# GDN sample states: two stacked f32r updates for eight fp32 ones, and the next head's state products between units of dense products

**Profile.** The page is one execution under the profiler, slowest core; times in us unless marked ns, Lnnn a source line. Parts: engine busy times, 40 slices in busy tenths (PEclk is TensorE's granted clock), DMA queues, the critical chain, the costliest instruction groups (busy, mean ns, idle before and its releaser), DMA issues.

```text
span 3136.8 us, 61267 instructions
## 1 busy us (share of the span) xinstructions
PE 3033.2 (97%) x24880; PEld 2937.7 (94%) x24880; DVE 1669.0 (53%) x2170; ACT 1182.1 (38%) x1582; POOL 111.8 (4%) x178
## 2 busy tenths in 40 slices
PE   8999999999999999999989999998999999999998
PEld 7999999999999989889988998878989999999998
DVE  5455445444454756556766556457455454455443
ACT  4333333333332633222263224345353333333333
POOL 1000000000200000001100001001000000000001
PEclk9999999999999999999999989989999999999999
DMA  5555556555454533234552336467545655555553
GB/s 168 168 164 161 173 155 167 168 168 167 142 155 146 163 108 105 86 108 128 184 174 86 100 112 200 127 200 262 168 133 167 168 166 168 155 162 168 168 170 113
DMA packets 598890, 482.49 MB, mean 154 GB/s; under 512 B 29010, under 2 KB 543549, under 8 KB 598365
## 3 DMA queue, kind: packets, MB, share of 16 engines
q1 hardware_dynamic: 575760, 428.45, 46.6%
q0 software_dynamic: 8592, 33.16, 3.4%
q10 hardware_dynamic: 14368, 18.43, 1.7%
HBM read 451.82 MB, written 28.10 MB: 153 GB/s over the span
## 4 chain that ended last, share of the span: by engine, by line
PE 85%; DVE 8%; ACT 4%; issue 2%; DMA 1%; ACTq 0%; DVEq 0%; SPq 0%; POOLq 0%
PE ps L395 25%; PE ps L397 24%; PE ps L396 24%; PE ps L1130 2%; DVE lo L762 2%; ACT hi L562 1%; PE ps L1125 1%; DMA raw<-in_w_branch 1%; PE ps L554 0%; DVE cvA L2094 0%; PE ps L1991 0%; PE ps L2387 0%; PE ps L1976 0%; DMA out_gdn_s<-s0A 0%; PE ps L1327 0%
## 5 line engine op out<-in xcount | busy, mean ns | idle before, releaser
L395 PE MATMUL ps<-xh,hi 128*128 128x288 f32 x4800 | 1451.0, 302 | 33.9 <-DVE lo L762 9.7
L396 PE MATMUL ps<-xl,hi 128*128 128x288 f32 x4800 | 1426.5, 297 | 0.0
L397 PE MATMUL ps<-xh,lo 128*128 128x288 f32 x4800 | 1425.7, 297 | 0.0
L762 DVE TENSOR_TENSOR lo<-raw,hi 128x1024 fp32r<-128x1024 f32 (+1 forms) x820 | 974.5, 1212 | 547.8 <-ACT hi L562 541.0
L562 ACT ACTIVATE hi<-raw 128x1024 fp32r<-128x1024 f32 (+1 forms) x820 | 832.3, 1042 | 825.4 <-PE ps L397 768.2
L395 PEld LDWEIGHTS ps<-xh,hi 128*128 128x128 f32 x4800 | 912.2, 190 | 54.9 <-issue 14.4
L396 PEld LDWEIGHTS ps<-xl,hi 128*128 128x128 f32 x4800 | 912.4, 190 | 1.2
L397 PEld LDWEIGHTS ps<-xh,lo 128*128 128x128 f32 x4800 | 912.6, 190 | 0.0
L397 PE MATMUL ps<-hidh,lo 128*128 128x288 f32 x1376 | 405.6, 295 | 0.0
L396 PE MATMUL ps<-hidl,hi 128*128 128x288 f32 x1376 | 405.1, 294 | 0.0
L395 PE MATMUL ps<-hidh,hi 128*128 128x288 f32 x1376 | 404.9, 294 | 0.0
(11 more groups left out here) (692 smaller groups left out, 1982.1 us busy)
## 6 DMA issues: line engine op xcount, KB each, us to landing
raw<-in_w_ff_up SPq DMA_DIRECT2D x688, 256.0 KB, 4.1
raw<-in_w_in SPq DMA_DIRECT2D x448, 256.0 KB, 3.0
raw<-in_w_ff_down SPq DMA_DIRECT2D x344, 256.0 KB, 3.5
raw<-in_w_out SPq DMA_DIRECT2D x64, 256.0 KB, 3.1
raw<-in_w_branch SPq DMA_DIRECT2D x48, 256.0 KB, 3.2
gatesD<-kept ACTq DMA_DIRECT2D x24, 288.0 KB, 3.9
gates<-gatesD POOLq DMA_DIRECT2D x8, 864.0 KB, 8.0
raw<-in_w_branch SPq DMA_DIRECT2D x48, 128.0 KB, 3.8
```

The costliest lines, as they stand in the source:

```text
L395: pe.matmul(out, w, rh, start=start, stop=False)
L396: pe.matmul(out, w, rl, start=False, stop=False)
L397: return pe.matmul(out, wl, rh, start=False, stop=stop)
L762: dve.tensor_tensor(lo[:, q, 0:wide], raw[:, q, 0:wide], hi[:, q, 0:wide].bitcast(F32), SUB).then_inc(lo_ready[q], 1)
```

**Old kernel.**

| what | value |
|---|---|
| time before, median of 3 runs | 3144.92 us (3142.92 to 3155.37) |
| the profiled execution: its time | 3138.52 us |
| the profiled execution: its span | 3136.8 us |
| PE busy | 3033.2 us, 97% of the span |
| DVE busy | 1669.0 us, 53% |
| ACT busy | 1182.1 us, 38% |
| mean granted clock of PE over the span | 0.98 |

**Reference program.**

```python
def step(s, xs):
    u_b, wk, at, qd, kd, gl = xs
    u = u_b - jnp.einsum('bhck,bhkv->bhcv', wk, s)
    o = jnp.einsum('bhck,bhkv->bhcv', qd, s) + jnp.einsum('bhij,bhjv->bhiv', at, u)
    s = gl[..., None, None] * s + jnp.einsum('bhck,bhcv->bhkv', kd, u)
    return s, o
```

**Modification.**

- Keys of the sample block are turned into three row groups (0 to 31, 32 to 63, 64 to 95) by plain matmuls with the identity in place of one transpose; the same line serves the prompt blocks, with one group. The decays `gc` and `gd` are made on the same 96 rows.
- A stacked key tile `kdS` in f32r is made once: rows 0 to 63 hold the rounded keys, rows 64 to 95 the rest of the rounding.
- u is stacked likewise: `zS` holds u, its rest after rounding, and u again; one transpose turns all to 96 rows, and DVE writes `um`, masked by sequence, in f32r (instead of the masked keys `kdm`). Two matmuls of 512 columns over 96 rows make the eight updates.
- `u_b` is no longer made beforehand: a product of `vb` and the solved triangle opens the accumulation of each head's deltas, and `zb` goes away for the samples.
- The next head's eight state products are split 2, 3, 3, with one unit behind the second and one behind the fifth. Of five units in a head, three now stand ahead of the updates and two behind them.

The core of the diff:

```diff
-                    mm = pe.transpose(cell(2, h, n, P), k_, ident[:, :])
+                    for rows in stacks(n):
+                        mm = pe.matmul(ps[rows, 4 + h // 4, h % 4 * P:h % 4 * P + P], k_, ident[:, :], start=True, stop=True)
...
-                    for u in blocks(n):
+                    for u in blocks(n) if n == P else ():
                         mm = pe.matmul(ps[u, 2 + h // 4, h % 4 * P:h % 4 * P + P], t["tt"][u, h, :], t["vb"][u, h, :], start=True, stop=True)
...
-                    def deltas(h):
+                    def deltas(h, pauses):
+                        pe.matmul(pairs(ps[:, 4, 0:64])[:, :, 0, :], t["vb"][0:32, h, :], seqs(t["tt"][0:32, h, :]),
+                                  start=True, stop=False, skip_group_check=True)
                         pe.wait_ge(sem(f"A_s0_{h % 3}"), 16 * (h // 3 + 1))
...
+                            if pauses and k in (1, 4):
+                                weave(1)
...
-                        e.mark(pe.transpose(ps[0:32, 5, 0:P], t["zT"][:, :], ident[:, :]), "ss_zt")
+                        e.mark(pe.transpose(ps[0:96, 5, 0:P], t["zS"][:, :, :].rearrange("p c t -> p (c t)"), ident[:, :]), "ss_zt")
...
-                        for k in range(NSEQ):
-                            mm = pe.matmul(psf[:, k * P:(k + 1) * P], t["kdm"][:, k, :], t["z"][0:32, h, :], start=True, stop=True)
+                        for k in range(2):
+                            mm = pe.matmul(ps[:, k, :].rearrange("p (b v) -> p b v", v=P), t["kdS"][0:96, h, :],
+                                           t["um"][:, 4 * k:4 * k + 4, :], start=True, stop=True)
...
+                    e.link(dve.tensor_copy(t["kdS"][rows, :, :], t["kd"][rows, :, :]))
+                    last = slice(64, 96)
+                    e.link(dve.tensor_tensor(t["kdS"][last, :, :], t["kd"][last, :, :], t["kdS"][last, :, :].bitcast(F32), SUB))
...
-                        e.mark(dve.tensor_copy(seqs(t["zT"][:, :]), pairs(ps[:, 4, 0:64])[:, :, 0, :]), "ss_zT_kept")
+                        made = pairs(ps[:, 4, 0:64])[:, :, 0, :]
+                        e.link(dve.tensor_copy(seqs(t["zh"][:, :]), made))
+                        for k in (0, 2):
+                            e.link(dve.tensor_copy(seqs(t["zS"][:, k, :]), made))
+                        e.mark(dve.tensor_tensor(t["zS"][:, 1, :], t["zS"][:, 0, :], t["zh"][:, :].bitcast(F32), SUB), "ss_zT_kept")
...
-                        e.mark(dve.tensor_tensor(t["z"][0:32, h, :], ps[0:32, 5, 0:P], t["zb"][0:32, h, :], ADD), "ss_z_kept")
+                        e.link(dve.tensor_tensor(t["um"][:, :, :], bc(ps[0:96, 5, 0:P], 1, NSEQ), bc(seqmask96, 2, P), MUL))
+                        e.mark(dve.tensor_copy(t["z"][0:32, h, :], ps[0:32, 5, 0:P]), "ss_z_kept")
```

More of the change, by code:

```diff
@@ L1100, in mask6, with stacked, stacks @@
             return ap.unsqueeze(1).unsqueeze(1).to_broadcast([P, 2, 3, CL])
+        def stacked(n):
+            return slice(0, n if n == P else 3 * n)
+        def stacks(n):
+            return [slice(0, n)] if n == P else [slice(n * k, n * k + n) for k in range(3)]
         def parity(r, par, n, m):
@@ L1837, in maps_A @@
                 t["s0", 2] = spent("s0A2", [P, NSEQ, P])
-                t["kdm"] = m("kdmA", [32, NSEQ, P])
-                t["zT"] = m("zTA", [P, 32])
+                t["kdS"] = Map(y_at, y_a)("kdSA", [P, 6, P], F32R)
+                t["um"] = m("umA", [3 * 32, NSEQ, P], F32R)
+                t["zS"] = m("zSA", [P, 3, 32])
+                t["zh"] = m("zhA", [P, 32], F32R)
                 t["wr"] = m("wrA", [P, 6, 2 * 32])
@@ L1921, in pe_mixA @@
                 e.need("A_g")
-                pe.matmul(ps[0:n, 1, 0:6], m["ui"][:, :], t["g"][0:n, :], start=True, stop=True)
-                pe.matmul(ps[0:n, 1, 8:14], m["same"][:, :], t["g"][0:n, :], start=True, stop=True)
+                for rows in stacks(n):
+                    pe.matmul(ps[rows, 1, 0:6], m["ui"][:, :], t["g"][0:n, :], start=True, stop=True)
+                    pe.matmul(ps[rows, 1, 8:14], m["same"][:, :], t["g"][0:n, :], start=True, stop=True)
                 for h in range(6):
@@ L1975, in deltas @@
                             u = slice(2 * TS * k, 2 * TS * k + 2 * TS)
-                            mm = pe.matmul(ps[:, 4, u], t["s0", h % 3][:, k, :], t["wr"][:, h, u], start=True, stop=True)
+                            mm = pe.matmul(ps[:, 4, u], t["s0", h % 3][:, k, :], t["wr"][:, h, u], start=False, stop=k == NSEQ - 1,
+                                           skip_group_check=True)
+                            if pauses and k in (1, 4):
+                                weave(1)
                         e.mark(mm, "ss_z")
-                    deltas(0)
+                    deltas(0, False)
                     for h in range(6):
@@ L2135, in dve_mixA @@
                 e.need("A_gc")
[L2136 to L2137 removed]
+                rows = stacked(n)
+                e.link(dve.tensor_copy(t["gc"][rows, :], ps[rows, 1, 0:6]))
+                e.link(dve.tensor_tensor(t["gd"][rows, :], ps[rows, 1, 8:14], t["gc"][rows, :], SUB))
                 for u in blocks(n):
```

24 lines of the change are left out of this document (10 added, 14 removed).

**Outcome.** Run time stayed within half a per cent, up by 0.27%.

The changed kernel takes 3152.1 us (median of 14 runs, 3145.5 to 3160.1); the kernel before, run beside it, 3144.4 (14 runs, 3137.6 to 3156.3). The ratio is 1.0027, with a 95% interval of 1.0015 to 1.0039: slower by 0.3%, which the interval tells from no change, but too little to count by the bound of 0.5% that the prediction set. The forecast was 3145 within 3135 to 3154. The time lies in the range, yet 7 us above the likeliest case and past that case's own 3150, close to the rival *states decide*. So the sum has to be looked at term by term.

What follows compares the result with a forecast made beforehand. PE was taken as full in the sample heads, with 9.7 us lost to half speed. Terms +1.4 + 2.4 - 2.5 + 1.1 - 2.7 + 1.4 + 0.8 - 1.5 = +0.4 on 3144.92 gave 3145 us, range 3135 to 3154.

Steps and rivals of the forecast that it cites:

- the likeliest case: Whole kernel: the forecast itself, median 3145 us, within 3140 to 3150, chance 0.62.
- states decide: Rival, state transfers: a store or load slower by 1 to 2 us, three times, +4 to +6, 3150 us; chance 0.13.
- f: State buffers in the heads: PE waits 2.8 us for states in place of 1.4, +1.4 us, 0 to 3.5.
- g: End of the loop: the wait for the squares behind the last store grows by +0.8 us, up to 1.5.
- h: Clock: first slow stretch gone, long one shorter, short one longer; sum -1.5 us, from -9.7 to +5.
- b: Samples' keys: 18 matmuls replace six transposes, plus decays and DVE's work on kdS; +2.4 us, 0.4 to 4.1.
- a: Prompt blocks' keys: twelve one-pass transposes become two-pass fp32 matmuls, +1.4 us, lower end 0.5.
- c: End of the solve: six matmuls of one kind stay of twelve alternating ones, -2.5 us.
- d: First deltas: new u_b product +0.4 and more DVE operations +0.7, sum +1.1 us, 0.5 to 1.3.
- e: Sample heads: cheaper updates, partly lost to waits for DVE; heads 8.05 us, head 2 7.4; sum -2.7 us.
- clock kept: Rival, clock: spreading shrinks the second and third slow stretches to one short one, clock term -8, 3138.5 us; chance 0.20.
- No cheaper updates: Rival, heads: the two updates take 1 us instead of 0.44, +3.4 us, inside the forecast's range; no separate chance given.

Runs made afterwards that it cites:

- e5: Kernel before with only the spreading of each next head's state products (2, 3, 3), fp32 updates kept: 3157.3 us, ratio 1.0039.
- e1: Changed kernel with six state buffers instead of three, so no load waits for a store: 3140.4 us, ratio 0.999.
- e7: Changed kernel with six state buffers and the squares released after the third state store instead of the last: 3135.0 us, ratio 0.9974.
- e11: Changed kernel with six buffers, early squares, prompts' transposes back, DVE's addition before the split, first deltas spread, four dense units moved into heads: 3126.2 us, ratio 0.9946.
- e6: Changed kernel with six state buffers, the first head's state products also spread among dense units: 3142.9 us, ratio 1.0.
- e12: Kernel before with six state buffers, early squares and four dense units moved into heads 0 to 3: 3135.3 us, ratio 0.9975.
- e2: Changed kernel with the spreading alone undone, each head's eight state products in one piece: 3148.2 us, ratio 1.0013.
- e3: Changed kernel with DVE's splitting of weights moved behind the addition and the new state in every head: 3145.6 us, ratio 1.0007.

**Why the prediction was right, and where its steps were not.**

The result, no change that counts, was forecast for the right reason: the cheaper updates are given back. But three terms that give it back (f, g and h) were too small, and one (b) too large. That the number came within 7 us owes something to luck: with b at its measured size the sum would have been 2.2 us lower, and further off.

- *a, turned keys of the prompts*: +1.4 forecast, +1.9 measured (4.63 less 3.67, twice). A second pass of 128 columns cost 0.16, not 0.12.
- *b, turned keys of the samples*: +2.4 forecast with ends of 0.4 and 4.1; measured +0.2 (2.19 less 2.57, plus 0.03 and 0.54), outside them. The products of this place take 2.19 us in place of 2.57 (rows above), so 18 turning products cost less than the six transposes. The decays cost 0.03; their 0.5 did not follow from the row that it named either, as eight of its twelve passes would be 1.0. A wait of 0.54 us for DVE is new in the solve, where `kdS` now stands ahead on DVE. The price per pass was read from products in two column halves; in three groups of 32 rows it is far lower. The page "TensorE: Matmul & The Clock Gate" of the Trainium skill, Part 3, gives 2.38 times for three column tiles, which the prediction turned into an estimate of 1.8 us. The four other passes of a head take 0.24 by the rows of before, so of the 2.19 us some 0.75 are left for the turning (an estimate): the trace is below the page's estimate too.
- *c, end of the solve*: -2.5 forecast. The six matmuls left (1857.14 to 1858.59) take 1.45 us where the twelve took 3.99: -2.5.
- *d, first deltas*: +1.1 forecast. From their first product (1861.98) to the transpose 3.47 us in place of 2.43: +1.0; DVE's wait is 1.19 as against 0.58.
- *e, heads*: 8.05 and 7.4 forecast, 8.04 and 7.41 measured, with the wait of 0.46 for the addition where it was put. This step was right to 0.02 us. By the rows four heads give 0.22, head 2 gives 0.86 and the last head, up to its wait for the squares, 1.26 (10.18 us against 11.44): -3.0. But the last part is no gain while PE then waits for the stores (g).
- *f, states*: +1.4 forecast (a wait of 2.8), +3.05 measured (4.45). New state, store, PE's arrival (10.3 us behind the updates) were right; the load was taken at 4.64 and took 6.31, beside a store which the quicker head 2 had brought forward, a store of gates and two loads of weights. That is the mis-sized term: its 1.67 us are all that the wait is too long by. *States decide* named a longer load and put it down to the weights, which are part of it.
- *g, squares*: +0.8 forecast, up to 1.5; measured +2.4 (4.16 less 1.78). Its own parts, 0.8 and 0.3, make 1.1, not 0.8; and the step failed at the cover: it counted one unit less and overlooked that a store, 5.0 us here, outlasts the 4.2 us between the last two new states, so that two stores in a row end behind the cover.
- *h, clock*: -1.5 forecast, from -9.7 to +5. Half speed before cost 9.8: 1.7 at the solve (half of 3.4), 6.3 in the first head (14.52 less 8.26), 1.8 in the fourth. After: 5.4 (13.40 less 8.05), 5.1 (13.1 less 8.05), 0.4 in head 4, which begins at half speed (8.48 less 8.05), and 2.7 at the squares (5.51 less 2.80). So +3.8. The stretch at the solve went as forecast; the long one stayed at 13.7 us where 10 was taken; the short one became 13.7 behind a wait three times as long; and one at the squares, for which the sum had nothing, is new. What sets the length of a stretch stays open: in e5 13.7 us stand behind a wait of 1.95.

Measured, without e: 1.9 + 0.2 - 2.5 + 1.0 + 3.05 + 2.4 + 3.8 = 9.85; the 7.1 of the two places leave some -2.8 for e, forecast as -2.7. Against the +0.4 of the forecast, f, g and h were too small by 1.65, 1.6 and 5.3 and b too large by 2.2. Of the signs named in advance the two waits fell outside: 4.45 us for states (2 to 3.5) and 4.16 for the squares (2.3 to 3.3).

That the long wait for a state and the half speed behind it come together is shown by e1 (both go with the buffers). How much of the loss is clock can be read from all runs, each of which gives its span and mean granted clock. Span times one less the clock, an estimate of what half speed cost (it takes PE as working all through), is 75.6 us on average for the changed kernel (14 runs, give or take 5) and 63.7 for the one before (35 runs beside e1, give or take 2). Span times the clock is 3075.5 and 3079.0. So by these averages the whole loss is clock (in the two profiles it is 9.7 of 12.9 us), and *h*, forecast as a gain of 1.5, is the step that failed most. Why half speed comes where it does stays open: in e7, with the wait for the squares at 0.4 us, 6.8 us of it still came 12 us behind them.

Of the rivals, *clock kept* fell, since half speed followed both of the longer waits. *No cheaper updates* is out: the two take 0.57 us (1884.09 to 1884.66), as the earlier trace rows had it.

**What to carry to other kernels.**

When a step on PE's path gets shorter, walk once round each buffer that its loop uses with the new times, and ask which transfers the quicker step now puts beside each other: here a store moved forward ran into the load that head 3 waited for. A long wait in a stretch of small products can cost itself and half speed behind it (here 4.45 us and then 13.7 at half speed), so take away the wait first (buffers, an earlier release) and judge the cheaper arithmetic afterwards. Alone the change was worth nothing; behind all cures it stood some 9 us ahead, most of it clock by the estimate above. And dense work that can stand anywhere is worth trying where the clock falls: with the first deltas spread and more units in the heads, the loop of e11 kept full clock, which e6 (spread only) and e12 (units only, with the old updates) did not.

**What was not expected of the hardware.**

- A busy PE does not keep the clock: in the three windows of e2, PE is busy for 13.1 of 13.1 us and has half speed in 6.6 of them. The order and kind of the products decided it: the same head at 7.4 to 8.05 us spread and at 10.4 in one piece.
- A stretch of half speed can hold a loop that runs at full clock otherwise: 37.5 us in e3, 30.7 in e5, while heads of the same order ran at 7.8 and 8.8 us, nearly or wholly at full clock, a little earlier or later.
- A state load of 512 KB took 6.31 us with a store of gates, a store of a state and two loads of weights issued 1.2, 2.2, 3.3 and 3.9 us into it, and 4.64 when two loads of weights were ending beside it and such stores came 2.9 and 3.7 us into it.
- The samples' keys, turned into three groups of 32 rows by products that write a group each, cost next to nothing: sixty passes in 2.19 us where thirty, with one transpose per head among them, had taken 2.57.
